# Token-by-weight products in two or four alternating column strips, and input sums of squares with ones as the stationary

## The chip, the cores and the metric

One Trainium2 chip, all 8 cores. Each core runs the same program on its own 32 of the 256 tokens; nothing is exchanged between cores. The time is that of the slowest core in device microseconds (us). Everything is float32 in memory, and the compiled program runs each float32 matmul as two passes, so the profile counts two MATMUL instructions for one call in the code.

## The reference

Two layers over 256 tokens of width 1024. Cut to what matters here:

```python
for i in range(2):
    mod = (silu(c) @ mod_w[i] + mod_b[i])                  # six rows of 1024
    xm = modulate(rmsnorm(x, norm_mix[i]), mod[0], mod[1])
    if i == 0:   # attention over the 256 context and 256 own tokens, and a pooled branch
        y = concat(attn, multiscale_pool) @ w_out          # [tokens, 1024] @ [1024, 1024]
    else:        # short convolution
        h = xm @ w_in                                      # [tokens, 1024] @ [1024, 3072]
        y = (bg * conv(cg * hv)) @ w_out                   # [tokens, 1024] @ [1024, 1024]
    x = x + mod[2] * y
    xf = modulate(rmsnorm(x, norm_ffn[i]), mod[3], mod[4])
    q = xf @ wq[i]                                         # [tokens, 1024] @ [1024, 1024]
    # product keys: top 16 of 128 x 128 keys per head, 8 heads -> 128 experts a token
    a = gelu(xf . u_tab[eid]);  y = sum(gate * a * v_tab[eid])
    x = x + mod[5] * y
```

`rmsnorm` divides each token by the root of the mean of its squares.

## The kernel before

A core keeps NT = 34 tokens in layer 0 (its 32 and one on each side for the convolution) and TOK = 32 in layer 1. Activations lie transposed, as `[128, 8 chunks, tokens]`: the model dimension is cut into NC = 8 chunks of 128 partitions.

**Weights** come as a stream of tiles of 1 MiB (`STREAM`), sent by SyncE's queue in a fixed order into a ring of 9 slots. `plan()` assigns the slots ahead of time; a tile is sent when the user of its slot is done, which is a wait on `ring_used` (a tile was multiplied) or on `combined` (a gathered token was used). The names: `mod0` to `mod6` are the tiles of the modulation rows, `wout`, `wq0`, `cout`, `wq1` are the 1024 x 1024 weights, 4 tiles each. The 12 tiles of the convolution's input weight (`cin`) have a buffer of their own, `big`, and are sent after `mod3`; the last two of them wait until 29 tokens are combined. The order after `mod3` is: `cin`, `mod4` (8 tiles), `cout`, `mod5`, keys, `wq1`, `mod6`.

**Token-by-weight products** (`product`, `linear`, line L460): the stationary is the activation `[128, 34 or 32 tokens]`, the moving operand 512 columns of weight. The output columns 0 to 511 are summed in PSUM partitions 0 to 33, and 512 to 1023 in partitions 64 to 97: first all 8 chunks of the one half, then all 8 chunks of the other. A tile holds four chunks of one half. `copy_half` on ScalarE and VectorE then copies the rows to SBUF, and `turn_rows` transposes them back with 4 transposes of 128 x 128. The products are `wout` (line of `mix`), `wq0`, the three of `cin`, `cout` and `wq1`; the first five have 34 tokens, the last two 32.

**Modulation rows** (`mod_tile`, L441) are products too, with a stationary of 32 columns; there the output is cut into four quarters that go to PSUM partitions 0, 32, 64 and 96, and successive matmuls go to successive quarters.

**The head**: x and the context come as `xa` (584 columns a chunk, four transfers). ScalarE squares them two chunks at a time (L785). TensorE then sums the squares over the model dimension with the squares as the stationary (128 x 128) and a column of ones as the moving operand, 40 calls (L494), after a wait for all four squares. ScalarE takes the root, VectorE the inverse, five small matmuls (L502, L503) spread it over the partitions, VectorE scales `xa` from PSUM (L963, L964). Six tiles of `mod0` are multiplied after the spread matmuls, two before. Then come the transposes of the modulation rows (L452), the modulation of `xa` chunk by chunk (L976), and the first product with it (L514).

**A layer's experts**: VectorE selects the top keys, GpSimd gathers a token's 128 rows of 8 KiB (L415, 1 MiB for one token) into one of 5 ring slots, VectorE makes the dot products (L1150), ScalarE the gelu (L886, L890), TensorE the weighted sum (`combine`, L709: a stationary of 34 or 32 columns for each of two halves of the output, at PSUM partitions 0 and 64). The next gather of a slot waits for that sum.

Of the kernel before, what the change touches and what calls it, by code (L numbers as in the profile page):

```python
# [10 lines left out]
ALU = mybir.AluOpType  # L11
# [7 lines left out]
P = 128  # L19
# [106 lines left out]

def through(name):

    return 1 + max(n for n, tile in enumerate(STREAM) if tile[0] == name)
# [25 lines left out]
def hybrid_kernel(nc, xa_in, xown_in, pack_in, rope_in, mod_t, win_t, q1r_t, qb_w, kvb_w, pool_w, wout_t, wq_t, cin_t, cout_t,  # L155
                  keys_t, uv0, uv1, out):
    uv = (uv0, uv1)
    with ExitStack() as ctx:
# [14 lines left out]
        cin = big[:].rearrange("p (t i n) -> p t i n", t=CIN_TILES, i=HC)  # L173
# [10 lines left out]
        end = at[0]  # L184

# [47 lines left out]
        rx = sb("rx", [P, KB + 1])  # L233
# [69 lines left out]
        def by_half(a):  # L303
            return a.rearrange("p (h i) t -> p h i t", h=2)

        def turned(b, n):

            return PS[:, b, :].rearrange("p (i h q) -> p h i q", i=HC, h=2)[:, :, :, 0:n]

        def half_rows(b, h, n):  # L310
            return PS[64 * h:64 * h + n, b, :]

# [108 lines left out]
        def _(e):  # L421
# [33 lines left out]
            def product(w, k, b, lhs, n):  # L455

                lo = k // 2 * 64
                for i in range(HC):
                    c = k % 2 * HC + i
                    ins = mm(PS[lo:lo + n, b, :], lhs[:, c, 0:n], w[:, i, :], start=c == 0, stop=c == NC - 1)  # L460
                return ins

            def linear(name, b, lhs, n):
                for k in range(TPW):
                    w = tile(name, k)[:].rearrange("p (i n) -> p i n", i=HC)
                    product(w, k, b, lhs, n).then_inc(S["ring_used"], 1)

            def turn_rows(k, source, b):

                e.wait_ge(S["row_halves"], 2 * (k + 1))  # L470
                for i in range(HC):
# [203 lines left out]
            def to_experts(layer, k, n):  # L675
# [4 lines left out]
                turn_rows((1, 6)[layer], y_rows, 4)  # L680
# [75 lines left out]
            turn_rows(5, y_rows, 6)  # L756
# [594 lines left out]
```

## Time and profile before

| | |
|---|---|
| Time, median of 3 runs | 593.59 us (589.85 to 603.86) |
| The profiled execution's own time | 593.65 us |
| Its span, slowest core (core 4) | 591.8 us |
| Spans of the eight cores | 587.1, 573.9, 587.5, 574.4, 591.8, 584.9, 589.8, 574.4 us |
| TensorE matmul busy | 448.5 us, 76% |
| VectorE, ScalarE, GpSimd busy | 184.1, 85.8, 69.7 us |
| Bytes moved | 160.63 MB, mean 271 GB/s |

The profile is that of the slowest core. About 2 us lie outside its span. Busy shares are means over stages that have different limits, so the rows that matter are those of the chain of waits (what released what, followed back from the last instruction) and those that cut the span into stretches.

### The profile page before, as it was taken

The numbers are of one execution on the slowest core, as the hardware profiler recorded it, in microseconds if no ns is written. First come the engines' busy times: TensorE is split into PE (matmuls) and PEld (weight loads), VectorE is DVE, ScalarE is ACT, GpSimd is POOL, SyncE is SP. The second block draws the span as 40 slices with busy tenths as digits, with TensorE's granted clock in tenths as the row PEclk, the third lists the DMA queues.
The fourth block names the chain that finished last, engine by engine and source line by source line (L and its number), as shares of the span: only waits on it lengthen the run. The fifth ranks groups of instructions, "written<-read, shape, count | busy, mean of one in ns | idle before, by whom it ended". The sixth has DMA issues, their size and how long they took to land.

```text
span 591.8 us, 4932 instructions; the slowest of 8 cores (573.9 to 591.8 us)
## 1 busy us (share of the span) xinstructions
PE 448.5 (76%) x1888; PEld 178.6 (30%) x1888; DVE 184.1 (31%) x462; ACT 85.8 (14%) x225; POOL 69.7 (12%) x92
## 2 busy tenths in 40 slices
PE   0899999998988882278777755999879209867876
PEld 0844586573452221011111111222233102111111
DVE  0044111311011057188444422001220933344333
ACT  3010100202230021013111112010011101111111
POOL 2000002000000001223332300000000032333220
PEclk9998956968699795556777865899889755677676
DMA  8999977324289799999999999997273049999992
GB/s 237 347 334 342 323 245 282 145 71 143 72 282 333 277 307 350 342 344 339 339 320 347 342 342 340 342 332 259 80 276 131 12 155 309 339 334 350 338 364 90
DMA packets 23864, 160.63 MB, mean 271 GB/s; under 512 B 3584, under 2 KB 3712, under 8 KB 4896
## 3 DMA queue, kind: packets, MB, share of 16 engines
q1 hardware_dynamic: 14336, 91.10, 45.1%
q0 software_dynamic: 9504, 69.21, 34.4%
q8 instruction: 15, 0.25, 0.2%
q14 instruction: 9, 0.07, 0.0%
HBM read 160.17 MB, written 0.13 MB: 271 GB/s over the span
## 4 chain that ended last, share of the span: by engine, by line
PE 51%; DMA 30%; DVE 12%; issue 3%; ACT 3%; POOL 1%; SPq 0%; ACTq 0%; DVEq 0%
DMA ring<-uv,index 28%; PE PS L460 15%; PE PS L441 7%; PE PS L709 5%; PE PS L494 3%; PE PS L514 3%; DVE ring L1150 3%; PE PS L558 2%; DMA big<-xa_in 2%; PE PS L572 1%; PE PS L594 1%; PE PS L518 1%; PE PS L608 1%; PE PS L622 1%; PE PS L626 1%
## 5 line engine op out<-in xcount | busy, mean ns | idle before, releaser
L709 PE MATMUL PS<-ring,coef 128*34 128x512 f32 (+1 forms) x264 | 104.9, 887 | 91.4 <-ACT coef L890 90.6
L1150 DVE CUSTOM_DVE_ANT_0 ring<-ring,PS 128x1024 f32<-128x1024 f32 x66 | 80.6, 1221 | 133.8 <-DMA ring<-uv,index 122.3
L415 POOL DMA_INDIRECT ring<-uv,index x66 | 62.7, 950 | 409.2 <-DVE gateT L1140 271.9
L700 PE MATMUL PS<-x_rows,pick_row 98*128 98x512 f32 x132 | 66.3, 598 | 0.0
L441 PE MATMUL PS<-ring,scol 128*32 128x512 f32 (+1 forms) x448 | 54.1, 612 | 0.0
L700 PEld LDWEIGHTS PS<-x_rows,pick_row 98*128 98x128 f32 x132 | 27.7, 260 | 83.6 <-issue 75.1
L709 PEld LDWEIGHTS PS<-ring,coef 128*34 128x34 f32 (+1 forms) x264 | 11.7, 132 | 132.3 <-ACT coef L890 130.2
L886 ACT ACTIVATE gelus<-dots 128x1 f32<-128x1 f32 x66 | 13.4, 203 | 202.5 <-DVE dots L1150 202.5
L460 PE MATMUL PS<-big,xf 128*34 128x512 f32 x96 | 34.8, 594 | 0.0
L460 PE MATMUL PS<-ring,xf 128*34 128x512 f32 (+1 forms) x64 | 28.2, 658 | 3.0 <-DVE xf L1075 3.0
L494 PE MATMUL PS<-ones,big 128*128 128x1 f32 (+1 forms) x80 | 15.7, 333 | 16.7 <-ACT big L785 16.7
L460 PE MATMUL PS<-ring,mix 128*34 128x512 f32 (+1 forms) x64 | 26.2, 623 | 2.6 <-DVE mix L1199 2.6
L1059 DVE COPY y_rows<-PS 34x512 f32<-34x512 f32 (+1 forms) x6 | 4.2, 692 | 57.0 <-PE PS L460 54.2
L441 PEld LDWEIGHTS PS<-ring,scol 128*32 128x32 f32 x448 | 14.1, 119 | 25.1 <-issue 22.1
L494 PEld LDWEIGHTS PS<-ones,big 128*128 128x128 f32 (+1 forms) x80 | 15.6, 314 | 16.7 <-issue 16.7
L890 ACT ACTIVATE coef<-gelus,gateT 128x1 f32<-128x1 f32 x66 | 19.5, 295 | 2.3 <-ACT gelus L886 0.2
L514 PE MATMUL PS<-big,ring 128*128 128x512 f32 x32 | 15.7, 653 | 1.8 <-DVE big L976 1.8
L460 PEld LDWEIGHTS PS<-big,xf 128*34 128x34 f32 x96 | 9.2, 112 | 25.5 <-issue 25.5
L558 PE MATMUL PS<-big,ring 128*128 128x72 f32 x64 | 13.9, 422 | 0.0
L558 PEld LDWEIGHTS PS<-big,ring 128*128 128x128 f32 x64 | 13.7, 332 | 0.1
L460 PEld LDWEIGHTS PS<-ring,xf 128*34 128x34 f32 (+1 forms) x64 | 6.9, 121 | 22.8 <-issue 19.6
L452 PE MATMUL PS<-pack,mod_rows 128*128 128x128 f32 x24 | 4.6, 312 | 11.8 <-ACT mod_rows L794 11.8
(215 smaller groups left out, 351.7 us busy)
## 6 DMA issues: line engine op xcount, KB each, us to landing
ring<-mod_t SPq DMA_DIRECT2D x48, 1024.0 KB, 13.8
big<-cin_t SPq DMA_DIRECT2D x12, 1024.0 KB, 20.7
ring<-wq_t SPq DMA_DIRECT2D x8, 1024.0 KB, 11.7
ring<-win_t SPq DMA_DIRECT2D x4, 1024.0 KB, 25.2
ring<-wout_t SPq DMA_DIRECT2D x4, 1024.0 KB, 6.7
ring<-cout_t SPq DMA_DIRECT2D x4, 1024.0 KB, 20.5
big<-xa_in SPq DMA_DIRECT2D x4, 584.0 KB, 10.0
big<-qb_w SPq DMA_DIRECT2D x1, 1152.0 KB, 16.9
```

The costliest lines, as they stand in the source:

```text
L415: g.indirect_dma_start(ring[slot][:], None, uv[layer], bass.IndirectOffsetOnAxis(ap=index[:, batch, col:col + 1], axis=0))\
L441: ins = mm(PS[g * MODW:(g + 1) * MODW, 3, 0:n], scol[:, c, :], w[:, i, g, :], start=c == 0, stop=c == NC - 1)
L460: ins = mm(PS[lo:lo + n, b, :], lhs[:, c, 0:n], w[:, i, :], start=c == 0, stop=c == NC - 1)
L494: ins = mm(PS[0:n, 0, gq:gq + 1], sqx[:, c, gq * P:gq * P + n], ones[:, 0:1], start=c == 0, stop=c == NC - 1)
L514: ins = mm(PS[:, 4 + m, :], w[:, c, m * P:(m + 1) * P], xa[:, c, 0:KV], start=c == 0, stop=c == NC - 1)
L518: ins = mm(PS[0:ROPE, 6, :], w1[:, c, P:P + ROPE], xa[:, c, 0:KV], start=c == 0, stop=c == NC - 1)
L558: ins = mm(PS[:, 0, gi * WIN:(gi + 1) * WIN], w[:, c, o * P:(o + 1) * P], xa[:, c, KV:XA], start=c == 0, stop=c == NC - 1)
L700: ins = mm(PS[:, 4 + 2 * (n % 2) + k, :], pick_row[:, t:t + 1].broadcast_to([64 + NT, P]), x_rows[:, k * 512:(k + 1) * 512], start=True, s ...
L709: ins = mm(PS[64 * h:64 * h + count, 2, :], band[:, NT - 1 - t:NT - 1 - t + count], ring[TOKEN_AT[n][0]][:, D + h * HALF:D + (h + 1) * HAL ...
L886: ch(act(gelus[:, n:n + 1], dots[:, n:n + 1], ACT.Gelu))
L890: act(coef[n % len(coef)][:, NT - 1:NT], gelus[:, n:n + 1], ACT.Copy, scale=gateT[:, batch, col:col + 1]).then_inc(S["coef"], 1)
L1150: v_.tensor_tensor_reduce(out=first, in0=first, in1=PS[:, b:b + 2, :].rearrange("p b t -> p (b t)"), scale=1.0, scalar=0.0, op0=ALU.mult, ...
```

## The change

It has two parts.

1. `product` now asks `strips_of(n)`: 2 strips for 34 tokens, 4 for 32. The output is cut into so many strips of columns (2 x 512 or 4 x 256), each with its own PSUM partitions, and for each chunk of the model dimension there is one matmul in every strip before the next chunk. The weight tiles are packed anew on the host (`full_rows`): a tile now holds two chunks of all 1024 columns. With four strips, two of them are copied by ScalarE and two by VectorE, in one instruction each of 64 partitions x 256 columns, and two transposes do instead of four.
2. The sums of squares of the input take the ones as the stationary (128 x 128) and the squares as the moving operand (512 and 72 columns), chunk by chunk as ScalarE delivers them. The sums then stand in every partition at once; the spread matmuls go, the root and the inverse are taken of 584 columns, and `xa` is scaled from SBUF in 8 instructions. All eight tiles of `mod0` now follow the sums.

```diff
+def strips_of(n):
+    return 4 if n <= P // 4 else 2
...
+        rx = sqx[:, 0, :]
...
             def product(w, k, b, lhs, n):
-                lo = k // 2 * 64
-                for i in range(HC):
-                    c = k % 2 * HC + i
-                    ins = mm(PS[lo:lo + n, b, :], lhs[:, c, 0:n], w[:, i, :], start=c == 0, stop=c == NC - 1)
+                strips = strips_of(n)
+                rows_, cols = P // strips, D // strips
+                for i in range(NC // TPW):
+                    c = k * (NC // TPW) + i
+                    for g in range(strips):
+                        ins = mm(PS[g * rows_:g * rows_ + n, b, 0:cols], lhs[:, c, 0:n], w[:, i, g * cols:(g + 1) * cols],
+                                 start=c == 0, stop=c == NC - 1)
                 return ins
...
-            def turn_rows(k, source, b):
+            def turn_rows(k, source, b, strips=2):
...
-            e.wait_ge(S["x_sq"], NC // 2)
-            for gq in range(KB + 1):
-                n = P if gq < KB else WIN
-                for c in range(NC):
-                    ins = mm(PS[0:n, 0, gq:gq + 1], sqx[:, c, gq * P:gq * P + n], ones[:, 0:1], start=c == 0, stop=c == NC - 1)
+            for c in range(NC):
+                e.wait_ge(S["x_sq"], c // 2 + 1)
+                mm(PS[:, 1, :], ones[:, 0:1].broadcast_to([P, P]), sqx[:, c, 0:KV], start=c == 0, stop=c == NC - 1)
+                ins = mm(PS[:, 2, 0:WIN], ones[:, 0:1].broadcast_to([P, P]), sqx[:, c, KV:XA], start=c == 0, stop=c == NC - 1)
             ins.then_inc(S["x_ss"], 1)
             e.wait_ge(S["silu"], 1)
-            for k in range(2):
-                mod_tile(0, k)
-
-            e.wait_ge(S["x_r"], 1)
-            for gq in range(KB):
-                mm(PS[:, 1, gq * P:(gq + 1) * P], rx[:, gq:gq + 1].broadcast_to([P, P]), ident, start=True, stop=True)
-            mm(PS[:, 2, 0:WIN], rx[0:WIN, KB:KB + 1].broadcast_to([WIN, P]), ident[0:WIN, 0:WIN], start=True, stop=True)\
-                .then_inc(S["x_spread"], 1)
-            mod_row(0, 2)
+            mod_row(0)
             mod_turn(0)
...
-            act(rx[:, 0:KB], PS[:, 0, 0:KB], ACT.Sqrt, bias=eps[:], scale=1.0 / D)
-            act(rx[0:WIN, KB:KB + 1], PS[0:WIN, 0, KB:KB + 1], ACT.Sqrt, bias=eps[0:WIN, :], scale=1.0 / D).then_inc(S["x_rt"], 1)
+            act(rx[:, 0:KV], PS[:, 1, :], ACT.Sqrt, bias=eps[:], scale=1.0 / D)
+            act(rx[:, KV:XA], PS[:, 2, 0:WIN], ACT.Sqrt, bias=eps[:], scale=1.0 / D).then_inc(S["x_rt"], 1)
...
-            e.wait_ge(S["x_spread"], 1)
+            ch(v_.reciprocal(rx, rx))
             for c in range(NC):
-                ch.inc(tt(xa[:, c, 0:KV], xa[:, c, 0:KV], PS[:, 1, :], ALU.mult))
-            ch.inc(tt(xa[:, :, KV:XA], xa[:, :, KV:XA], per_token(PS[:, 2, 0:WIN], WIN), ALU.mult))
+                ch.inc(tt(xa[:, c, :], xa[:, c, :], rx, ALU.mult))
...
-def halves(w):
-    n = w.shape[1] // HALF
-    return w.reshape(2, HC, P, n, HALF).transpose(3, 0, 2, 1, 4).reshape(2 * n, P, TILE)
+def full_rows(w):
+    n = w.shape[1] // D
+    return w.reshape(TPW, NC // TPW, P, n, D).transpose(3, 0, 2, 1, 4).reshape(n * TPW, P, TILE)
```

TensorE's instructions at the head, before (`big` holds the squares, and later `xa`; 128x1 is the output's shape):

```order
1 L494 MATMUL PS<-ones,big 128x1 [waits x_sq,pack_landed,const]
2 L494 MATMUL PS<-ones,big 128x1 x31
3 L494 MATMUL PS<-ones,big 72x1 x8
4 L441 MATMUL PS<-ring,scol 32x512 [waits landed0,silu]
5 L441 MATMUL PS<-ring,scol 32x512 x3
6 L441 MATMUL PS<-ring,scol 32x512 [waits landed1]
7 L441 MATMUL PS<-ring,scol 32x512 x3
8 L502 MATMUL PS<-pack,rx 128x128 [waits x_r]
```

and in the changed kernel, where the line numbers of TensorE's block are 10 higher at first:

```order
13 L505 MATMUL PS<-big,ones 128x512
14 L506 MATMUL PS<-big,ones 128x72
15 L505 MATMUL PS<-big,ones 128x512
16 L506 MATMUL PS<-big,ones 128x72
17 L451 MATMUL PS<-ring,scol 32x512 x32
18 L462 MATMUL PS<-pack,mod_rows 128x128 x4
19 L518 MATMUL PS<-big,ring 128x512 x16
```

The 40 matmuls of one output column and the wait for the inverse (`x_r`) are gone; 8 pairs of 512 and 72 columns stand in their place, and all the `mod0` tiles follow in one piece.

TensorE in layer 1, from the convolution's output weight (`cout`, operand `mix`) to the query product (`wq1`, operand `xf`), before:

```order
160 L460 MATMUL PS<-ring,mix 32x512 x16
161 L441 MATMUL PS<-ring,scol 32x256 x32
162 L472 MATMUL PS<-pack,y_rows 128x128 x4
163 L452 MATMUL PS<-pack,mod_rows 128x128 x2
164 L479 MATMUL PS<-ones,xsq 32x1 x8
165 L484 MATMUL PS<-pack,r_x 128x32
166 L460 MATMUL PS<-ring,xf 32x512 x16
167 L472 MATMUL PS<-pack,y_rows 128x128 x4
```

and now:

```order
171 L472 MATMUL PS<-ring,mix 32x256 x32
172 L451 MATMUL PS<-ring,scol 32x256 x32
173 L485 MATMUL PS<-pack,y_rows 128x128 x2
174 L462 MATMUL PS<-pack,mod_rows 128x128 x2
175 L492 MATMUL PS<-ones,xsq 32x1 x8
176 L497 MATMUL PS<-pack,r_x 128x32
177 L472 MATMUL PS<-ring,xf 32x256 x32
178 L485 MATMUL PS<-pack,y_rows 128x128 x2
```

Nothing changes its place: 16 matmuls of 512 columns have become 32 of 256 in four strips, and 4 transposes 2. For the products of 34 tokens the count and the shape stay (16 of 34x512); only the strip to which each goes alternates.

## Rows read from the trace of the kernel before

**Rows 1.** Chain of waits, in order of time: start us, us, what.

```profile
16.75 15.70 PE PS L494 x80
...
37.06 5.33 PE PS L441 x48
...
45.49 15.67 PE PS L514 x32
...
177.35 12.18 PE PS L460 x32
...
196.30 13.71 PE PS L460 x32
...
339.88 19.58 DMA ring<-uv,index
...
374.77 12.17 PE PS L460 x32
386.94 3.57 PE PS L441 x32
390.50 22.53 PE PS L460 x64
...
417.63 12.46 PE PS L460 x29
...
431.56 3.45 PE PS L441 x54
...
440.36 14.56 PE PS L460 x32
```

**Rows 2.** Timeline, weight loads of `wout` where the sum changes halves.

```profile
182.46 0.14 PEld L460 LDWEIGHTS PS<-ring,mix 128*34 128x34 f32 x3 [0.32 <-issue]
```

**Rows 3.** Timeline, TensorE, two of the 34 combines of layer 0.

```profile
257.66 1.93 PE L709 MATMUL PS<-ring,coef 128*34 128x512 f32 x4 [0.86 <-ACT coef L890]
...
278.20 1.05 PE L709 MATMUL PS<-ring,coef 128*34 128x512 f32 x4 [0.35 <-ACT coef L890]
```

**Rows 4.** SyncE's sends from 8.2 to 9.5 us: time to landing, min/median/max.

```profile
L325 SPq DMA_DIRECT2D ring<-mod_t x1: 608/608/608, 8.4 to 8.4; - x1
L325 SPq DMA_DIRECT2D ring<-win_t x1: 3023/3023/3023, 9.0 to 9.0; - x1
...
DMA to landing us min/median/max: 31.2/32.5/33.7
```

**Rows 5.** Timeline, the head's ScalarE and VectorE, and a later transpose of modulation rows.

```profile
15.43 1.18 ACT L785 ACTIVATE big<-big 128x1168 f32<-128x1168 f32 x1 [1.33 <-DMA big<-xa_in]
...
37.10 4.87 DVE L963 TENSOR_TENSOR big<-big,PS 128x512 f32<-128x512 f32 x8 [2.52 <-PE PS L503]
...
228.30 1.11 PE L452 MATMUL PS<-pack,mod_rows 128*128 128x128 f32 x4 [8.38 <-ACT mod_rows L794]
```

**Rows 6.** Stretches: length, busy PE, PEld, DVE, ACT, POOL, PEclk, DMA share, GB/s.

```profile
186.00:198.00 12.00, 7.63 (x33) 3.02 (x32) 3.05 (x7) 1.27 (x3) 0.00 (x0) 0.77 0.98 350
198.00:207.00 9.00, 9.00 (x25) 2.48 (x24) 0.00 (x0) 0.00 (x0) 0.00 (x0) 0.93 0.65 219
...
234.00:360.00 126.00, 80.89 (x196) 19.08 (x196) 57.40 (x134) 19.22 (x69) 32.55 (x34) 0.66 0.99 340
360.00:410.00 50.00, 45.71 (x180) 13.28 (x181) 5.14 (x11) 5.04 (x10) 0.00 (x0) 0.87 0.99 340
410.00:425.00 15.00, 12.08 (x36) 3.66 (x35) 3.45 (x10) 1.18 (x2) 0.00 (x0) 0.89 0.02 9
```

**Rows 7.** Timeline, SyncE's sends: start us, us from first to last.

```profile
207.04 133.47 SPq L360 DMA_DIRECT2D big<-cin_t  x12
...
390.70 37.79 SPq L325 DMA_DIRECT2D ring<-wq_t  x4
```

**Rows 8.** The send of the last `mod4` tile, with its time to landing.

```profile
L325 SPq DMA_DIRECT2D ring<-mod_t x1: 328/328/328, 357.3 to 357.3; - x1
...
DMA to landing us min/median/max: 25.3/25.3/25.3
```

More of the change, by code:

```diff
@@ L172, in hybrid_kernel @@
         big = sb("big", [P, CIN_TILES * TILE])
-        cin = big[:].rearrange("p (t i n) -> p t i n", t=CIN_TILES, i=HC)
+        cin = big[:].rearrange("p (t i n) -> p t i n", t=CIN_TILES, i=NC // TPW)
         at = [0]
@@ L301, in per_token, with by_half, turned, two_strips @@
             return a.unsqueeze(1).broadcast_to([P, NC, n])
[L303 to L308, printed above, removed]
+        def by_half(a, strips=2):
+            return a.rearrange("p (h i) t -> p h i t", h=strips)
+        def turned(b, n, strips=2):
+            i = NC // strips
+            return PS[:, b, 0:i * P].rearrange("p (i h q) -> p h i q", i=i, h=strips)[:, :, :, 0:n]
         def half_rows(b, h, n):
             return PS[64 * h:64 * h + n, b, :]
+        def two_strips(b, h):
+            return PS[64 * h:64 * h + 64, b, 0:D // 4]
         block = ctx.enter_context(nc.Block())
@@ L464, in linear @@
                 for k in range(TPW):
-                    w = tile(name, k)[:].rearrange("p (i n) -> p i n", i=HC)
+                    w = tile(name, k)[:].rearrange("p (i n) -> p i n", i=NC // TPW)
                     product(w, k, b, lhs, n).then_inc(S["ring_used"], 1)
-            def turn_rows(k, source, b):
+            def turn_rows(k, source, b, strips=2):
                 e.wait_ge(S["row_halves"], 2 * (k + 1))
-                for i in range(HC):
+                for i in range(NC // strips):
                     ins = nc.tensor.transpose(PS[:, b, i * P:(i + 1) * P], source[:, i * P:(i + 1) * P], ident)
@@ L679, in to_experts @@
                 linear(f"wq{layer}", 1, xf, n)
-                turn_rows((1, 6)[layer], y_rows, 4)
+                turn_rows((1, 6)[layer], y_rows, 4, strips_of(n))
                 for c in range(NC):
@@ L755, in _ @@
             mod_row(5)
-            turn_rows(5, y_rows, 6)
+            turn_rows(5, y_rows, 6, strips_of(TOK))
             mod_turn(5)
@@ L1059, in copy_half, with copy_strips, residual @@
                 v_.tensor_copy(y_rows[64:64 + n, :], half_rows(b, 1, n)).then_inc(S["row_halves"], 1)
-            def residual(b, n, layer, r, to):
-                g_ = mrow(layer, r).rearrange("p (h i) -> p h i", h=2).unsqueeze(3).broadcast_to([P, 2, HC, n])
-                ch(tt(by_half(xt[:, :, 0:n]), turned(b, n), g_, ALU.mult))
+            def copy_strips(b, n):
+                if strips_of(n) == 2:
+                    copy_half(b, n)
+                else:
+                    v_.tensor_copy(y_rows[64:P, 0:D // 4], two_strips(b, 1)).then_inc(S["row_halves"], 1)
+            def residual(b, n, layer, r, to, strips=2):
+                g_ = mrow(layer, r).rearrange("p (h i) -> p h i", h=strips).unsqueeze(3).broadcast_to([P, strips, NC // strips, n])
+                ch(tt(by_half(xt[:, :, 0:n], strips), turned(b, n, strips), g_, ALU.mult))
                 return tt(to, own(layer), xt[:, :, 0:n], ALU.add)
@@ L1200, in _ @@
             e.wait_ge(S["ring_used"], through("cout"))
-            copy_half(5, TOK)
+            copy_strips(5, TOK)
             e.wait_ge(S["rows_turned"], 6)
-            residual(6, TOK, 1, 2, own(1)).then_inc(S["x_new"], 1)
+            residual(6, TOK, 1, 2, own(1), strips_of(TOK)).then_inc(S["x_new"], 1)
             inverse_root(2, TOK)
@@ L1208, in _ @@
             e.wait_ge(S["ring_used"], through("wq1"))
-            copy_half(1, TOK)
+            copy_strips(1, TOK)
             low_rows(1, TOK)
@@ L1297 @@
         "pool_w": a["pool_w"][0].transpose(1, 0, 2),
-        "wout_t": halves(a["ab_w_out"][0]),
-        "wq_t": np.stack([halves(a["peer_wq"][i]) for i in range(LAYERS)]),
-        "cin_t": halves(cin),
-        "cout_t": halves(a["c_w_out"][0]),
+        "wout_t": full_rows(a["ab_w_out"][0]),
+        "wq_t": np.stack([full_rows(a["peer_wq"][i]) for i in range(LAYERS)]),
+        "cin_t": full_rows(cin),
+        "cout_t": full_rows(a["c_w_out"][0]),
         "keys_t": a["peer_keys"].transpose(0, 2, 4, 1, 3).reshape(LAYERS, P, HEADS, KEYS),
```

14 lines of the change are left out of this document (8 added, 6 removed).

## The prediction

> **What bounds the kernel now.** I read the chain of waits first, in order of time. It has four stretches with different limits. From 0 to 234 us it is TensorE with small steps of the others between; in it stand the sums of squares, 15.70 us, and the products of `wout` and `wq0`, 12.18 and 13.71 us [rows 1]. From 234 to 363 us it is the gathers of layer 0. From 363 to 479 us it is TensorE again, with `cin` (12.17 + 22.53 us), `cout` (417.63 to 431.56, 13.9 us) and `wq1` (14.56 us) [rows 1]. The rest is the gathers of layer 1. A faster product is worth something only where the transfers have time to spare, so I then cut the span into stretches for their DMA share: 0.98 in 186:198, 0.65 in 198:207, 0.99 in 234:360 and in 360:410, and 0.02 in 410:425 [rows 6]. The transfers are full for nearly all of 186 to 410 us, and have a hole just after.
>
> **What a strip is worth.** One pass of 512 columns starts 0.43 us after the one before at full clock: 12.17 us for 32 passes [rows 1] would be 0.38, but the records show that where the sum moves from the lower half to the upper, four passes overlap others (the load row with x3, [rows 2]); 28.5 slots of 0.4285 us give 12.2. So a pass in another strip already runs beside its neighbours. The combines say the same of alternating two strips: four passes take 1.05 us at full clock, two slots and not four, and 1.93 us at half clock [rows 3] (full is 2.4 GHz, half 1.2, the two levels of the granted clock). For four strips there are the modulation rows: 32 passes of 512 columns in 3.57 us, 0.112 us each, and 54 passes of 256 columns in 3.45 us, 0.064 us each [rows 1]. The second is above half of the first (0.056), so a small pass has a floor, and I use 0.064. At half clock, slots double: 0.107 us for 256 columns in four strips, 0.427 us for 512 in two.
>
> The Trainium skill, "TensorEngine Tiling (Array Packing)", Key Properties, says that changing the tiling mode, not just the tile, drains TensorE. All matmuls of one product here have one width of strip, so by that rule the drain comes at most once a product; it would cost what the last pass has over its slot, and 16 drains would turn the saving into a loss, which is the third rival. The two slots of the combines speak against a drain at each change of strip.
>
> **Part 1, layer 1 and the convolution.** These are on the chain from 363 to 479 us.
> - `cin`: 96 passes in two strips, 48 slots x 0.4285 = 20.6 us plus 0.2 us of tail, against 34.7: saves 13.9. TensorE is at full clock there, as the 0.43 us slots say.
> - `cout`: 13.9 us against a warm 12.2 means that 4 slots ran at half clock, 3.4 us. In four strips those 3.4 us hold 32 passes of 0.107, the other 32 take 0.064 each: 3.4 + 2.05 + 0.2 = 5.7, saves 8.2. Bounds: all at half clock 6.9, all at full clock 4.3.
> - `wq1`: (14.56 - 12.17) / 0.4285 = 5.6 slots, 4.8 us at half clock, 45 passes; then 19 x 0.064 = 1.2, and 0.2: 6.2, saves 8.3. Bounds 6.9 and 4.3.
> - Copies and transposes: a copy of 64 x 256 instead of 34 x 512, and 2 transposes for 4. No row shows the copy; between nothing and half of a 0.7 us step, I take 0.25 after `wq1`; after `cout` it hides under `mod5` (3.45 us, [rows 1]), which stays. The transposes save 0.2 twice. Together 0.7.
>
> Sum 31.1 us, if the weights are there. Keep the old times, counted from the last gather. `cin` starts at 374.8 and its first third now ends at 381.7. `mod4` is next; its last tile is sent at 357.3 and lands at 382.6 [rows 8], wanted at 384.4. The backlog of transfers ends at 410 [rows 6]; its last piece is the first `wq1` tile, sent at 390.70 [rows 7]. The other three wait for slots that `cout` frees, which is why nothing moves in 410:425. `cout` would now start at 403.7 (its old 417.6 less 13.9) and free the slots from about 405, while the backlog still runs, so the three follow it at 1.05 MB / 340 GB/s = 3.1 us each: 413, 416, 419.5, up to 422.5 if the next tile sent shares the engines. `wq1` would start at 440.4 - 13.9 - 8.2 - 0.2 = 418.1 and wants its last tile at 422.5. It fits, with 0 to 3 us to spare; the hole in the transfers pays for all of this part.
>
> **Part 1, layer 0.** `wout`: 16 slots x 0.4285 + 0.2 = 7.1 against 12.2, saves 5.1. `wq0`: 3.6 slots or 3.1 us at half clock, 7 passes; 25 x 0.214 = 5.3 and 0.2: 8.6 against 13.7, saves 5.1. So the top-k and the first gather come 10.2 us earlier. But what ends this stage is the last gather (the piece of 19.58 us from 339.88, [rows 1]), behind a queue that is full. The bytes before it are the same: the rest of `mod3`, ten `cin` tiles sent from 207.04 [rows 7], 34 gathers, two more `cin` tiles. Sooner gathers only share with `cin`. What can be won is idle time of the DMA engines: 0.35 x 9 us = 3.15 us in 198:207 [rows 6], where the queue waits for the slots of `wq0`; these now come free before the queue runs dry at about 200 us. I take 3.15.
>
> The row shows 0.99 with gathers from GpSimd's queue and weights from SyncE's both under way. The Trainium skill, "DMA: Bandwidth & Descriptors", Issuing engines are not separate DMA queues, says that transfers of all issuing engines run on the same 16 DMA engines and interleave. By that rule the stage gives 3.15 us, and without it 10.2.
>
> **Part 2.** The last squares are ready at 16.6 us [rows 5], the sums at 32.45 [rows 1]. Now the sums run along: per chunk two passes of 512 columns and two of 72. For 512 the rows give 0.43 to 0.85, for 72 I bound by 0.05 and 0.43; at half clock about 4.3 us for two chunks, so four such groups from 8.3 us end by 26 at the latest, 17.5 at the earliest. That looks like 7 to 15 us. But next on TensorE are the eight `mod0` tiles, and the last is sent at 8.4 and lands 31.2 us later, at 39.6 [rows 4]. Before, TensorE was done with it at 37.06 + 5.33 = 42.4. Now it waits for it, and then runs 8 passes in four strips at half clock, since it stood mostly idle: two slots of 0.85 us with four strips side by side, and 0.2 of tail, 1.9 us, end at 41.5; the transposes take 1.11 instead of 0.67 [rows 5]. The first product starts at 42.4 + 3.1 = 45.5 now, and at 41.5 + 3.1 + 0.45 = 45.05 then: saves 0.4. Bounds: 1.8 at full clock, and -0.5 if the tiles land a little later because more is queued behind them. The first `kv` tile, sent at 9.0, lands at 42.7 and doesn't hold it.
> What VectorE gets: an inverse and 8 products of 584 columns. The products read SBUF; near 4.87 / 8 = 0.61 us for 512 [rows 5] they take 0.7, together 5.6. The inverse has no row of this size: 0.15 to 1.3 us. The root on ScalarE, two steps and a table load, some 2.5 us. From 26 at the latest this ends by 36, cover 5 us and more before VectorE is wanted at 43; without the wait for `mod0` it would be on the path.
>
> **Sum.** 31.1 + 3.15 + 0.4 = 34.7 us. Against the profiled execution's own 593.65 (the median of the runs is 593.59, so no shift): 559. Everything that is PE-bound between the head and 177 us moves by 0.4 alone.
>
> **The rivals.**
> 1. The gathers of layer 0 take the gain of `wout` and `wq0` whole: 593.65 - 31.1 - 10.2 - 0.4 = 552. For it: they start 10 us sooner. Against: the 0.99 [rows 6]. Chance 0.1, counting what lies between.
> 2. The weights become the bound between the two gathers. `wq1` has 0 to 3 us to spare; if the queue falls behind by a tenth of its 50 us backlog, `wq1` waits 5 us, and `mod4` may wait as well: 562 to 567. Chance 0.17.
> 3. Slower: every change of strip waits until the pass before has left the array. A pass lasts 0.592 us in the records against its slot of 0.4285, so 0.165 us for each of 96 + 64 + 64 passes in place of the overlap: `cin` 96 x 0.592 = 56.8 (+22), `cout` and `wq1` 64 x 0.38 = 24.3 (+10 each), `wout` and `wq0` +6 each: 648. It decides as soon as the overlap is lost, since there are now 15 or more changes where there was one. Against it are both [rows 2] and [rows 3]. Chance 0.02.
> 4. Two strips overlap in part only, at a slot of 0.6 us for a pair instead of 0.43: `cin` 28.8 instead of 20.6, 567; with no overlap in two strips and all of it in four, 593.65 - 17.2 - 0.4 = 576. Chance 0.08.
> 5. The change does next to nothing, because another core becomes the slowest or the strips run one by one with no drain: 585 to 593. The spans before are 573.9 to 591.8, and all cores run the same products, so little speaks for it. Chance 0.03.
>
> **How the numbers follow.** The forecast has 0.6, with a range of its own of 555 to 563 from the bounds of `cout` and `wq1` (-2.6 to +1.9), of the head and of the layer-0 idle. The range of 549 to 569 takes in rivals 1 and 2 and the better part of rival 4, and leaves out about 0.1 to 0.15. A measurement of this kernel tells a change of 2% from none, here 12 us: faster by more 0.94, within 0.04, slower 0.02.
>
> **What the profile would show.** Right: `cin` in two pieces of about 7 and 14 us, `cout` 5.7, `wq1` about 6; a DMA share near 1 from 186 to the last gather with the first gather sent about 10 us sooner and the last landing only 3 us sooner; no hole of 15 us after the backlog; a wait of TensorE for the last `mod0` tile, and the first product within 1 us of its old start. Wrong: waits of `wq1` or `mod4` for landings (rival 2); a last gather 8 us sooner or more (rival 1); passes that start a full slot apart in spite of the strips (rivals 3 to 5); or the scaling of `xa` ending after 43 us.

## The result and the profile after

The changed kernel takes 555.14 us (median of 10 runs, 551.98 to 569.46) against 592.88 us of the kernel before beside it (588.36 to 603.86). The ratio is 0.937, 95% interval 0.933 to 0.941: by the medians 37.7 us less. The profiled execution took 552.83 us, with spans of 546.6, 541.9, 551.0, 539.6, 546.8, 542.6, 541.4 and 550.5 us; its slowest core is core 2. Comparisons leave out runs in which one die's clock was disturbed.

The chain of waits after, core 2 (start us, us, what). Lines have moved: L472 is the product (L460 before), L451 the modulation tiles (L441), L518 the first product (L514).

```profile
7.88 29.80 DMA ring<-mod_t
37.72 1.98 PE PS L451 x8
...
43.25 15.98 PE PS L518 x32
...
71.72 1.00 PE PS L451 x8
75.27 1.86 PE PS L451 x8
...
175.53 7.02 PE PS L472 x32
...
188.66 9.76 PE PS L472 x32
...
334.53 19.21 DMA ring<-uv,index
...
369.31 6.99 PE PS L472 x32
...
379.87 13.86 PE PS L472 x64
...
398.32 5.35 PE PS L472 x64
...
412.01 5.39 PE PS L472 x64
```

Against [rows 1], on the slowest core of each: `wout` 12.18 to 7.02 us, `wq0` 13.71 to 9.76, `cin` 12.17 + 22.53 to 6.99 + 13.86, `cout` 13.93 to 5.35, `wq1` 14.56 to 5.39. The sums of squares, 15.70 us of this chain, are gone from it: in their place stands the landing of the last `mod0` tile. The last gather landed at 359.5 us and lands at 353.7, so 5.7 us of the saving are made before it; 1.8 of them stand already at the start of `wout`, which moved from 177.35 to 175.53 us.

The weight loads of `wout` now come two to a slot of 0.43 us from its start to its end (timeline), where [rows 2] had such an overlap once:

```profile
175.92 0.12 PEld L472 LDWEIGHTS PS<-ring,mix 128*34 128x34 f32 x2 [0.31 <-issue]
176.35 0.12 PEld L472 LDWEIGHTS PS<-ring,mix 128*34 128x34 f32 x2 [0.31 <-issue]
```

The head after (timeline): the first two `mod0` tiles (the sums are done at 19.2 us), the inverse and the scaling on VectorE, and the last `mod0` tile, for which TensorE waits.

```profile
19.10 1.92 PE L451 MATMUL PS<-ring,scol 128*32 128x512 f32 x16
...
21.55 3.80 DVE L970 RECIPROCAL big<-big 128x584 f32<-128x584 f32 x1 [16.71 <-ACT big L793]
...
25.39 5.50 DVE L972 TENSOR_TENSOR big<-big 128x584 f32<-128x584 f32 x8
...
37.72 1.93 PE L451 MATMUL PS<-ring,scol 128*32 128x512 f32 x8 [1.17 <-DMA ring<-mod_t]
```

VectorE is done with the scaling at 30.9 us and is next wanted at 41.5, so its longer inverse costs nothing. The first product starts at 43.25 us; over the eight cores its mean start went from 44.4 to 43.9.

Stretches after, with the columns of [rows 6]:

```profile
186.00:198.00 12.00, 9.98 (x42) 2.70 (x39) 1.48 (x4) 0.26 (x1) 0.00 (x0) 0.72 0.98 337
198.00:207.00 9.00, 7.81 (x94) 3.03 (x92) 5.54 (x21) 3.49 (x5) 0.00 (x0) 1.00 0.99 346
...
350.00:400.00 50.00, 39.22 (x224) 12.40 (x226) 9.09 (x21) 6.23 (x12) 0.00 (x0) 0.81 1.00 346
400.00:415.00 15.00, 11.98 (x169) 6.66 (x165) 2.93 (x9) 1.43 (x4) 0.00 (x0) 0.84 1.00 345
415.00:430.00 15.00, 11.12 (x146) 5.46 (x138) 9.36 (x40) 3.26 (x5) 0.00 (x0) 0.85 0.63 255
```

The two holes of [rows 6] are filled: the DMA share in 198:207 is 0.99 instead of 0.65, and the 15 us at 0.02 in 410:425 have no counterpart while the products run. The transfers are idle only from 425 us (0.90 in 420:425, 0.01 in 425:430), and `wq1` ends at 417.4. SyncE's sends show why the holes are filled. They come earlier (compare [rows 7]), with the `cin` tiles 10 us ahead of before and the `wq1` tiles close behind one another:

```profile
197.16 138.10 SPq L370 DMA_DIRECT2D big<-cin_t  x12
...
380.14 23.05 SPq L335 DMA_DIRECT2D ring<-wq_t  x4
```

**The cores are not alike.** Both kernels have 22 passes with a single moving column (2.6 us) at 72 to 78 us, which were not changed. On seven of the eight cores, in each of their profiled executions, the granted clock falls there from 1.0 to 0.5 (2.4 to 1.2 GHz). On some of them it is back at 1.0 within 4 us; on others it stays at 0.5 for over 20 us. The kernel before, core 1 and then core 4:

```profile
75.00:78.00 3.00, 3.00 (x15) 1.51 (x8) 0.15 (x1) 0.00 (x0) 0.00 (x0) 0.50 1.02 309
80.00:84.00 4.00, 4.00 (x38) 4.00 (x37) 0.00 (x0) 0.00 (x0) 0.00 (x0) 1.00 0.91 270
```

```profile
76.00:84.00 8.00, 8.00 (x40) 5.96 (x40) 1.82 (x4) 0.52 (x2) 0.00 (x0) 0.52 0.99 318
```

In the chain above (core 2, where it stays) the 8 passes of the modulation tile ahead of the 22 take 1.00 us and those of the next tile 1.86. Where the clock stays at half, the 64 passes of 72 columns that follow take 13.9 us instead of 7.4 (grouped rows of the kernel before, core 4 and then core 1: busy us, mean ns):

```profile
L558 PE MATMUL PS<-big,ring 128*128 128x72 f32 x64 | 13.9, 422 | 0.0
```

```profile
L558 PE MATMUL PS<-big,ring 128*128 128x72 f32 x64 | 7.4, 276 | 0.0
```

I call a core on which it stays a late core. Before, five of eight cores were late (mean span 588.2 us against 574.2 of the other three); after, two (550.8 against 543.2). Late cores start `wout` at 174 to 177 us, the others at 165 to 168. In every profiled execution that has a late core the slowest core is one, so which cores are late moves the chip's time. Beside the times I therefore use the mean over the eight cores' spans of the compared runs, which scatters less.

### The profile page after: what moved, and what is told of

Its sections match the earlier page's. It is cut to its first block, busy times and chain, and to the rows that moved or that the text cites. A ratio compares the mean times of both kernels' runs of the same rounds, so it can differ in the third digit from the quotient of the medians.

```text
span 551.0 us, 4934 instructions; the slowest of 8 cores (539.6 to 551.0 us)
## 1 busy us (share of the span) xinstructions
PE 401.1 (73%) x1890; PEld 158.2 (29%) x1890; DVE 187.1 (34%) x460; ACT 85.9 (16%) x225; POOL 70.0 (13%) x92
## 4 chain that ended last, share of the span: by engine, by line
PE 42%; DMA 36%; DVE 12%; issue 4%; ACT 3%; POOL 1%; SPq 1%; ACTq 0%; POOLq 0%; DVEq 0%
DMA ring<-uv,index 30%; PE PS L472 9%; PE PS L451 6%; DMA ring<-mod_t 5%; PE PS L713 5%; PE PS L518 3%; PE PS L562 3%; DVE ring L1165 2%; PE PS L576 2%; PE PS L598 1%; PE PS L522 1%; POOL ring L425 1%; PE PS L612 1%; PE PS L626 1%; PE PS L630 1%
## 5 line engine op out<-in xcount | busy, mean ns | idle before, releaser
L713 PE MATMUL PS<-ring,coef 128*34 128x512 f32 (+1 forms) x264 | 100.0, 847 | 95.8 <-ACT coef L901 95.4
L451 PE MATMUL PS<-ring,scol 128*32 128x512 f32 (+1 forms) x448 | 58.1, 643 | 14.7 <-DMA ring<-mod_t 14.7
L713 PEld LDWEIGHTS PS<-ring,coef 128*34 128x34 f32 (+1 forms) x264 | 11.5, 130 | 134.6 <-ACT coef L901 133.3
L451 PEld LDWEIGHTS PS<-ring,scol 128*32 128x32 f32 x448 | 13.0, 121 | 45.6 <-DMA ring<-mod_t 26.2
L472 PE MATMUL PS<-big,xf 128*34 128x512 f32 x96 | 21.0, 593 | 0.0
L518 PE MATMUL PS<-big,ring 128*128 128x512 f32 x32 | 16.0, 662 | 1.8 <-DVE big L984 1.8
L472 PE MATMUL PS<-ring,xf 128*32 128x256 f32 (+1 forms) x96 | 15.1, 597 | 3.0 <-DVE xf L1090 3.0
L505 PE MATMUL PS<-big,ones 128*128 128x512 f32 x16 | 11.1, 785 | 7.6 <-ACT big L789 7.6
L472 PE MATMUL PS<-ring,mix 128*32 128x256 f32 (+1 forms) x96 | 12.4, 537 | 2.6 <-DVE mix L1214 2.6
L562 PE MATMUL PS<-big,ring 128*128 128x72 f32 x64 | 13.9, 422 | 0.0
L562 PEld LDWEIGHTS PS<-big,ring 128*128 128x128 f32 x64 | 13.7, 332 | 0.1
L406 POOL TENSOR_TENSOR big<-big 128x284 f32<-128x284 f32 (+3 forms) x4 | 1.9, 476 | 90.1 <-DVE big L1009 89.8
L1041 DVE CUSTOM_DVE_ANT_0 big<-big,PS 128x512 f32<-128x512 f32 x4 | 2.8, 688 | 21.5 <-ACT big L848 21.3
L472 PEld LDWEIGHTS PS<-big,xf 128*34 128x34 f32 x96 | 5.5, 112 | 15.3 <-issue 15.3
L518 PEld LDWEIGHTS PS<-big,ring 128*128 128x128 f32 x32 | 6.8, 216 | 10.5 <-issue 9.2
```

Source lines behind the costliest of these rows:

```text
L451: ins = mm(PS[g * MODW:(g + 1) * MODW, 3, 0:n], scol[:, c, :], w[:, i, g, :], start=c == 0, stop=c == NC - 1)
L472: ins = mm(PS[g * rows_:g * rows_ + n, b, 0:cols], lhs[:, c, 0:n], w[:, i, g * cols:(g + 1) * cols], start=c == 0, stop=c == NC - 1)
L505: mm(PS[:, 1, :], ones[:, 0:1].broadcast_to([P, P]), sqx[:, c, 0:KV], start=c == 0, stop=c == NC - 1)
L518: ins = mm(PS[:, 4 + m, :], w[:, c, m * P:(m + 1) * P], xa[:, c, 0:KV], start=c == 0, stop=c == NC - 1)
L562: ins = mm(PS[:, 0, gi * WIN:(gi + 1) * WIN], w[:, c, o * P:(o + 1) * P], xa[:, c, KV:XA], start=c == 0, stop=c == NC - 1)
L713: ins = mm(PS[64 * h:64 * h + count, 2, :], band[:, NT - 1 - t:NT - 1 - t + count], ring[TOKEN_AT[n][0]][:, D + h * HALF:D + (h + 1) * HAL ...
```

## The experiments

Twelve kernels, in three groups; each group shared a chip with runs of the kernel before (medians 596.1, 592.4 and 600.4 us; means over cores in the compared runs 583.6, 582.4 and 587.2 us).

### The parts one by one

**e1_layer0_only.** The kernel before, with two alternating strips in `wout` and `wq0` alone.

```diff
+                if name in ("wout", "wq0"):
+                    for k in range(TPW):
+                        w = tile(name, k)[:].rearrange("p (i n) -> p i n", i=NC // TPW)
+                        for i in range(NC // TPW):
+                            c = k * (NC // TPW) + i
+                            for g in range(2):
+                                ins = mm(PS[g * 64:g * 64 + n, b, :], lhs[:, c, 0:n], w[:, i, g * HALF:(g + 1) * HALF], ...)
```

> The kernel before, with the two alternating strips in wout and wq0 alone. Both products should take 7.0 and about 9.8 us as in the changed kernel, and the first gather should be sent about 9 us sooner. Theory (the transfers are full from 186 us to the last gather, so only their idle time can be won): 3 to 5 us less than before, about 589. Rival (the gain of the products goes through whole): 9 us less, about 584.

Measured: 586.89 us, ratio 0.989 (0.978 to 1.000), about 7 us less; mean over cores 576.6, 7.0 less. The products are as forecast:

```profile
174.37 7.02 PE PS L470 x32
...
187.50 9.93 PE PS L470 x32
```

The interval holds both theories, so the time decides nothing on the layer-0 gathers; e11 asks again from the other side. Its profiled execution had one late core of eight instead of five, though the two programs are the same up to 174 us: which cores are late is a matter of the execution. A late core starts `wout` some 10 us later, so four fewer such cores can make up to 5 us of the mean. A measure without them is the way from the start of `wout` to the last dot product of layer 0. Its mean over the cores is 176.6 us here and 180.9 before: of 8.9 us saved in the two products, 4.2 arrive at the last gather.

**e2_cin_and_layer1_only.** The converse: `wout` and `wq0` old, the head old, the new product for `cin`, `cout` and `wq1`.

> The changed products of cin, cout and wq1 alone; wout, wq0 and the head as before. Theory (these products stand on the chain behind the last gather, and the transfers have a hole there that pays for the weights): 31 to 34 us less than before, about 560. Rival (the weights become the bound, or the saving is shared with the layer-0 part): 22 to 27 us less, and wq1 waits for landings.

Measured: 556.7 us, ratio 0.935 (0.928 to 0.942), mean over cores 547.3, 36.3 less. That is as fast as the whole change, and 5 us more than the 31.1 of this part. Its products have the durations of the changed kernel (`wout` and `wq0` those of before). The trace says where the 5 us are. From the last dot product of layer 0 to that of layer 1, the stage that this part changes, the mean over the cores is 188.7 us against 220.3 before: 31.6 less. The rest stands ahead of that stage, where the two programs are the same: `wout` starts at 166.2 us in the mean instead of 171.7, with one late core instead of five. So this part gives what was forecast for it, which is nearly all of the gain, and the parts measured one by one add up to more than the whole because of the cores' clocks.

**e3_head_only.** The kernel before with the new sums of squares alone (the second part of the diff, unchanged).

> The kernel before, with the sums of squares of the input by ones as the stationary alone. The sums end at about 23 us instead of 32.45. Theory (the last mod0 tile's landing at 38 to 40 us takes over): the first product with xa starts 0.4 to 2.2 us sooner, and the time is 0.4 to 2.5 us less, about 591. Rival (the sums were the bound): 7 us or more less, about 585.

Measured: 592.3 us, ratio 0.991 (0.987 to 0.995), 5.4 us less; mean over cores 581.1, 2.5 less. The first product starts at 43.8 us in the mean, 0.5 earlier, and `wout` 2.3 us earlier, with three late cores instead of five; that is the size of the 2.5 us in the mean over cores. By its interval the time fell by 2.9 to 8.0 us, more than was expected; what it has beyond the clocks' share is left open.

### What hides the head

**e5_light_mod0_before and e6_light_mod0_after.** In both kernels seven of the eight `mod0` tiles send 64 columns only, and all products of `mod0` read the eighth tile. The modulation rows of layer 0 are thus computed from the wrong weights; the instructions and their sizes stay.

```diff
-                    send(source[of][k], TILE_AT[n])
+                    part = source[of][k]
+                    send(part[:, 0:64] if of == "mod0" and k < 7 else part, TILE_AT[n])
...
-                w = tile(f"mod{which}", k)[:]...
+                w = tile(f"mod{which}", k if which else 7)[:]...
```

> The kernel before, but seven of the eight mod0 tiles send 64 of their 2048 columns, and all eight products of mod0 read the eighth tile, so 7 MB less is moved in the head and the modulation is not the reference's. The sums of squares (end 32.45 us) and the six mod0 tiles behind them set the first product with xa: both theories expect its start near 45 us, as before.

> The same in the changed kernel. Theory (in the changed kernel the landing of the last mod0 tile hides what the sums save): without those transfers the first product with xa starts at 33 to 40 us, 6 to 12 us before that of the kernel before with the same cut. Rival (the new sums save nothing of their own, or the scaling of xa by 584 columns on VectorE holds the path): it starts within 2 us of the other.

Measured, one execution each: 590.91 us with the old sums, no different from before, and 545.81 with the new. The first product starts at 44.7 us in the mean with the old sums and at 33.2 with the new, 11.5 us apart, where with whole tiles they were 0.5 apart. So the change takes over 10 us of work out of the head, and the landing of `mod0` hid it, as the forecast had it. The chain of e6:

```profile
21.61 3.81 DVE big L971
25.45 5.52 DVE big L973 x8
...
32.84 15.87 PE PS L519 x32
```

Without the wait for `mod0` the inverse and the scaling on VectorE are on the path, the second thing the prediction said of this cover.

The 22 one-column passes come 11 us sooner in e6 than in the changed kernel (at 61 to 67 us), and so does the fall of the clock, on six cores of eight.

**e7_after_again.** The changed kernel once more, as the control of this chip.

> The changed kernel itself, on the same chip as the next one, for a comparison on one chip. Expected: 0.93 to 0.94 of the kernel before.

Measured: 556.69 us, ratio 0.941 (0.938 to 0.944), mean over cores 547.6, 34.8 less.

### The strips

**e9_two_strips_everywhere.** `strips_of` returns 2 for all products.

```diff
-    return 4 if n <= P // 4 else 2
+    return 2
```

> The changed kernel with two strips of 512 columns for cout and wq1 too, where it has four of 256. Theory (four strips give what the modulation rows show, and the start of both products at half clock counts): cout and wq1 take 8.5 to 9.5 us each instead of 5.4, the time is 6 to 8 us more than the changed kernel, 0.95 of before. Rival (the weights' landings bound wq1 anyway, at most one of the two gains is real): 3 us more or less.

Measured: 563.36 us, ratio 0.943 (0.934 to 0.951); in the compared runs 4.5 us over e12 on the same chip by the medians and 5.0 in the mean over cores. `cout` (30 passes, and the last 2 behind two of the modulation tile) and `wq1`:

```profile
401.02 8.15 PE PS L472 x30
409.17 0.22 PE PS L451 x2
409.39 0.39 PE PS L472 x2
...
418.34 8.78 PE PS L472 x32
```

From 401.02 to 409.78 are 8.76 us, and `wq1` takes 8.78, instead of 5.35 and 5.39: 6.8 us in the two products, and about 5 in the time. Four strips are worth that over two.

**e10_strip_loop_outside.** The same tiles and passes, but all four passes of a strip within a tile before the next strip (two calls, two passes each).

```diff
-                for i in range(NC // TPW):
-                    c = k * (NC // TPW) + i
-                    for g in range(strips):
+                for g in range(strips):
+                    for i in range(NC // TPW):
+                        c = k * (NC // TPW) + i
```

> The changed kernel with the two loops of a tile exchanged: both chunks of a strip, then the next strip, so two calls (four passes) go to one strip before the next. In the kernel before, four passes overlapped at the one change of strip, 3.5 slots of 32 were saved there. Theory (passes of another strip start beside those under way, several deep): nearly all is kept, each third of cin takes 7 to 8 us, the time is within 2 us of the changed kernel. Rival (a pass overlaps only its direct neighbour in another strip): three of four slots stay, each third of cin takes 10 us, cout and wq1 8 us or more, and the time is 12 us or more above the changed kernel.

Measured: 558.75 us against 558.67 of e12, with too few runs for an interval. The durations settle it:

```profile
369.83 7.02 PE PS L472 x32
...
398.89 5.39 PE PS L472 x64
```

They are within 0.04 us of the alternating order (6.99 and 5.35 us). TensorE overlaps four passes of one strip with four of the next, as the row with x3 of [rows 2] had suggested at the one change of half of the kernel before.

### Where the layer-0 gain went

**e11_without_layer0_part and e12_after_third.** e11 is the changed kernel with the old `wout` and `wq0`; e12 is the changed kernel beside it, 5 rounds each.

```diff
+                if name in ("wout", "wq0"):
+                    for k in range(TPW):
+                        w = tile(name, k)[:].rearrange("p (i n) -> p i n", i=HC)
+                        lo = k // 2 * 64
+                        for i in range(HC):
+                            c = k % 2 * HC + i
+                            ins = mm(PS[lo:lo + n, b, :], lhs[:, c, 0:n], w[:, i, :], ...)
```

> The changed kernel with wout and wq0 as before (one half after the other). Theory (the transfers are full to the last gather, wout and wq0 are worth their idle time alone): 1 to 5 us more than the changed kernel, although the two products take 9.2 us longer. Rival (their gain goes through): 9 us more.

> The changed kernel, for comparison on the chip of the three others: 0.935 to 0.94 of the kernel before.

Measured: e11 565.13 us, 0.9425 (0.936 to 0.949); e12 558.67, 0.933 (0.927 to 0.939). In the compared runs e12 is 4.7 us faster by the medians and 3.2 by the means over cores; the last dot product of layer 0 comes 3.4 us earlier on its late cores (four in both) and 3.5 on the others. The two ratios differ by 0.010 with an uncertainty of about 0.009, too wide alone against the 0.015 that all of the 9.1 us would be; the landings and the means over cores decide. Of 9.1 us saved in the two products 3 to 5 arrive at the end, near the 3.15 us of idle DMA, and rival 1 (all of it) falls. From the start of `wout` to the last dot product the means over cores are 181.9 us (e11) and 177.4 (e12): 4.5 less, and 4.0 less from the kernel before to the changed one. "DMA: Bandwidth & Descriptors" of the Trainium skill (Issuing engines are not separate DMA queues), by which GpSimd's gathers and SyncE's weights interleave on the same 16 engines, agrees.

e11 also shows rival 2 at work in a small size. Chain, core 0:

```profile
402.96 4.53 PE PS L472 x48
407.51 14.36 DMA ring<-wq_t
421.91 1.11 PE PS L472 x16
```

The tile that waited for the third slot of `cout` lands at 421.87 us, and the last quarter of `wq1` waits for it. `wq1` ends at 423.0 instead of 422.1, which a start at 416.66 and 5.39 us would give (e2 has the same start). The cost is 0.9 us, and over cores and runs `wq1` lies between 5.3 and 7.4 us. In the changed kernel's profile four of eight cores have this wait (`wq1` 5.7 to 6.7 us), in e7's six (up to 7.4), but the slowest core of neither.

### What bounds it now

**e4_cin_tiles_early.** The changed kernel with three of the twelve `cin` tiles sent ahead of the full stretch, one at 80 us and two in the hole between 90 and 150 us; a small buffer that lay on them is moved.

```diff
+            stream_n(("mod2", 0))
+            send_cin(CIN_TILES - 1)
+            stream_n(("mod2", 7))
+            e.wait_ge(S["q_out"], 1)
+            e.wait_ge(S["v_out"], KB)
+            for k in CIN_EARLY:
+                send_cin(k)
```

> The changed kernel, with three of the twelve cin tiles (5, 6 and 11) sent between 90 and 150 us, where the transfers have idle time, instead of in the full stretch before the last gather of layer 0; one small buffer moves to make room. All arithmetic is as in the changed kernel. Theory (bytes over 340 GB/s set the time of the last gather): 3 tiles x 3.1 us less, 7 to 10 us less than the changed kernel, about 546. Rival (the gathers' own round trip of 5 slots sets the pace, with the share of 0.99 only its symptom): within 2 us of the changed kernel, 555.

Measured: 548.14 us, ratio 0.921 (0.916 to 0.925), mean over cores 537.6, 46.0 less. Against the changed kernel's 0.937 that is 9.7 us more. SyncE's sends, then the hole, in e4:

```profile
79.87 1.27 SPq L370 DMA_DIRECT2D big<-cin_t  x1
...
122.21 0.83 SPq L370 DMA_DIRECT2D big<-cin_t  x2
...
199.11 129.19 SPq L391 DMA_DIRECT2D big<-cin_t  x9
```

```profile
90.00:150.00 60.00, 57.08 (x295) 34.40 (x295) 10.99 (x25) 11.67 (x22) 3.21 (x9) 0.81 0.54 193
```

and the same stretch of the changed kernel:

```profile
90.00:150.00 60.00, 57.08 (x283) 34.42 (x282) 10.99 (x25) 11.68 (x22) 3.21 (x9) 0.78 0.43 154
```

Three tiles at 1.05 MB and 338 GB/s are 9.3 us. Of the 9.7, whose intervals leave some 6 to 13 open, the trace shows 7.1 at the place in question: the last dot product of layer 0 comes at 338.4 us in the mean over the cores and at 345.5 in the changed kernel, both with two late cores. The rival (within 2 us) falls: the gathers of layer 0 end when the bytes before them are through, and bytes taken out of that stretch are time.

**e8_dense_sums_early.** e4, and the sums of squares of the latent keys and queries also with the ones as stationary: 4 passes of 512 and 6 of 64 columns in place of the passes with one column, and no spreading matmuls.

```diff
-                    ins = mm(PS[:, 0, kc:kc + 1], ckv_sq[:, m, kc * P:(kc + 1) * P], ones[:, 0:1], ...)
+                ins = mm(PS[:, 2, :], ones[:, 0:1].broadcast_to([P, P]), ckv_sq[:, m, :], ...)
...
-                ins = mm(PS[0:QS, 1, 0:1], hq_sq[:, m, :], ones[:, 0:1], ...)
+                ins = mm(PS[:, 1, 0:QS], ones[:, 0:1].broadcast_to([P, P]), hq_sq[:, m, :], ...)
```

> The kernel with three cin tiles sent early, and the sums of squares of the compressed keys and of the queries also taken with ones as the stationary (2 x 512 and 3 x 64 columns in place of 8 x 1 and 3 x 1 columns and five spread matmuls). In the profiles of before and after, the cores that end last are those on which the granted clock falls to half at about 75 us, just after those one-column sums, and the products of 72 columns then take 13.9 instead of 7.3 us. Theory: with denser work there the fall comes on fewer cores, so all cores reach wout at 160 to 166 us, and the time is 8 to 11 us under that of the kernel with early cin tiles alone (0.92 of before), 0.90 to 0.91 of before. Rival (the fall comes from something else and stays): only the 2 to 3 us of removed instructions, 0.916 of before.

Measured: 540.82 us, ratio 0.914 (0.910 to 0.918), the fastest version, 15.9 us under e7 on the same chip. Its chain, core 0, and the stretch in which the clock fell elsewhere:

```profile
75.83 1.91 PE PS L559 x4
77.74 0.61 PE PS L565 x6
...
79.35 7.30 PE PS L574 x64
```

```profile
76.00:84.00 8.00, 8.00 (x60) 6.14 (x60) 5.40 (x4) 0.93 (x2) 0.00 (x0) 1.00 1.01 308
```

On all eight cores the granted clock is 1.0 throughout 68 to 108 us, and all eight take 7.4 us for the 72-column passes. The mean over cores is 47.2 us under before, only 1.3 more than e4's 46.0, but the slowest core lies 4.1 us above the mean instead of 8.3 in e4 and 7.3 in e7, so the time gained 3.9 us (0.9207 to 0.9142). That is nearer the rival's value than the theory's, though the fall, which the rival kept, is gone. The theory took it that the slowest core falls to the level of the others. But in the profiled execution the slowest is core 0 (541.6 us), which started `wout` at 165.5 us and is not a late one, and the cores that are not late have a mean of 533.5 us in e4 and 534.3 here, on another chip: what the late cores gain, the others don't.

In each of the other thirteen profiled executions the clock fell on three to eight cores and stayed on one to five. In nine of them (before, after, e1 to e7: 55 falls on 72 cores) every fall begins between 1.3 us before the end of the 22 one-column passes and 0.6 us after it. With the falls of e6, which come as much sooner as the passes do, and none on eight cores where these passes are gone, the link to them is well supported. That they and no other instruction of these few us are the cause, and that the dense sums prevent it always, is not shown by one execution of e8.

## Why the time came out as predicted, and which steps missed

The forecast was 559 us with 549 to 569; measured are 555.1, and 37 to 38 us saved (37.7 by the medians) against 34.7.

- **cin**: 20.6 + 0.2 us forecast, 6.99 + 13.86 = 20.85 measured. The slot of 0.4285 us, read where four passes overlapped at one change of half, holds for whole products. "TensorEngine Tiling (Array Packing)" of the Trainium skill, Key Properties, lets a change of tiling mode drain TensorE, and not a change of tile alone. The trace agrees: with 32 passes in 6.99 us there was no room for a drain at each change of strip (rival 3), and none for a slot of 0.6 (rival 4).
- **cout and wq1**: 5.7 and 6.2 forecast, 5.35 and 5.39 measured. The granted clock is 0.68 over either product:

```profile
398.32:403.67 5.35, 5.35 (x68) 2.93 (x72) 0.00 (x0) 0.00 (x0) 0.00 (x0) 0.68 0.98 346
412.01:417.40 5.39, 5.35 (x64) 2.65 (x64) 0.00 (x0) 0.00 (x0) 0.00 (x0) 0.68 0.97 331
```

  Between the levels 0.5 and 1.0 that makes 3.4 us at half clock in each. For `cout` this is what was forecast; for `wq1` the 4.8 us of before were kept and were too long. The other term that was mis-sized is the slot of 0.064 us at full clock, 3.45 us over 54 passes. The modulation tile has 64 passes, and in the kernel before ten of them stand beside the last passes of `cout`:

```profile
429.69 0.63 PE L441 MATMUL PS<-ring,scol 128*32 128x256 f32 x4
430.55 0.63 PE L441 MATMUL PS<-ring,scol 128*32 128x256 f32 x6
```

  In the changed kernel's chain all 64 take the same time:

```profile
403.67 3.45 PE PS L451 x64
```

  That is 0.054 us each, half of the 0.112 of 512 columns, so the floor for small passes that the prediction read from this row is not there. With 32 passes of 0.107, 32 of 0.054 and 0.2 of tail the sum is 5.35 us.
- **Copies and transposes**: the copies are 0.38 and 0.43 us, against 0.59 on ScalarE and 0.69 on VectorE for 34 x 512:

```profile
403.73 0.38 ACT L808 ACTIVATE y_rows<-PS 64x256 f32<-64x256 f32 x1 [8.74 <-PE PS L472]
403.73 0.43 DVE L1074 COPY y_rows<-PS 64x256 f32<-64x256 f32 x1 [5.47 <-PE PS L472]
```

  From the last gather's landing to the first gather of layer 1 the slowest cores went from 119.2 to 87.0 us: 32.3 less, of which 31.6 are in the three products, so 0.7 for the rest, as forecast. From the last dot product of layer 0 to that of layer 1 the mean over the cores fell by 31.0, forecast 31.1.
- **Layer 0, the missed size**: `wq0` was forecast at 8.6 us with 3.1 of them at half clock, and takes 9.76. By its slots of 0.857 and 0.4285 us that is 5.4 us at half clock, where I had kept the 3.1 of before: a product that is shorter doesn't keep the clock's timing of the old one. It saved 3.95 us and not 5.1. It did not matter, because the transfers set the end of this stage. There the 3.15 us of idle DMA came about as forecast (e11: 3.2 to 4.7). The first gather, 11.6 us sooner on the slowest cores, made the last land 5.7 sooner, 1.8 us of both from the start of `wout`.
- **The head**: 0.4 us forecast, 0.5 measured in this pair of traces. The mean start of the first product scatters from execution to execution by as much: with the old head and whole tiles it is 44.1 to 44.8 us (before, e1, e2), with the new one 43.8 to 44.8 (nine traces). The reason given, that `mod0` lands too late, is shown by e6.
- **The step that failed**: "The inverse has no row of this size: 0.15 to 1.3 us". It takes 3.80 us for 584 columns, three times the upper bound, since I bounded a division by rows of multiplications and small inverses. The cover for it was given as 5 us and more, and it held: scaling ended at 30.9 us, bound 36. A kernel without the wait for `mod0` would pay for it, as e6 does.
- **What the sum did not know**: the mean over cores fell by 34.8 us (e7) and 37.4 (e12), the sum's 34.7 at the lower end. In the two profiled executions it fell by 37.9: 3.1 up to the start of `wout`, where the head has 0.5 and the program is otherwise the same, 4.0 from there to the last dot product of layer 0, and 31.0 behind it. So the most part of the 3 us above the forecast is the clock, which stays at half on two cores instead of five; the rest is in layer 0. That the time, which is one core's, splits in the same way is not shown. The prediction took the slowest core for one like the others; it was one that ran 64 passes at half clock, and such cores were 14 us behind the rest.
- **Rival 2** was real on some cores, 0 to 2 us (e11, e7): the "0 to 3 us to spare" were used up there.

What stays open: why the clock comes back within 4 us on some cores and stays at half for 20 us on others with the same program. In the same nine executions, the 20 long falls began 0.6 us or more before the end of the one-column passes (18) or 0.6 us behind it (2), and the 35 short ones nearer to it; this is a pattern and no cause. It also stays open how much of e3's surplus in the time is due to it.

## What to carry to other kernels

If the stationary is 64 columns wide or narrower, cut the output into as many column strips as fit and let every weight tile hold all strips, so that short runs of passes in different strips follow one another; each pass need not alternate. Before counting the gain, cut the span into stretches by DMA share: a faster product is worth its saving only up to the next hole in the transfers, and where there is no hole the next gain is in moving bytes into one. Look at all cores: the slowest may be slow for a reason (here a clock lost at one-column matmuls) that is not where the change is.

## What the runs showed of the hardware

- An inverse on VectorE takes 3.80 us for 128 x 584 float32, 6.5 ns a column (3.35 us for 512 in e8), against 0.69 us for a product of the same size (5.50 us for 8).
- Passes in different strips overlap even when four of one strip stand ahead of four of the next (e10: 6.99 and 7.02 us for 32 passes of 512 columns).
- Four strips of 256 columns take 5.35 us for 64 passes, 3.4 of them at half clock; two strips of 512 columns take 8.76 us for the same work (e9).
- With one-column passes TensorE can be busy throughout and yet lose its clock. In the kernel before, seven of eight cores lose it between 1.3 us before and 0.2 us after the end of 22 such passes: core 1 has 0.50 in 75:78 and 1.00 in 80:84, core 4 has 0.52 in 76:84, all with TensorE busy to the full.
